# A hybrid convolutional trunk on eight cores: how its first x and weights are loaded and its first two normalisations ordered

## The chip, the cores and the metric

The kernel runs on the 8 NeuronCores of one Trainium2 chip. Each core computes one prompt sequence and 16 of the 128 sample sequences; no core waits for another. The time is in device microseconds, from the launch to the end of the slowest core; runs are compared by their medians. Of the profiled execution there are also the spans of the cores, from the first to the last instruction of each.

## The reference

One layer of a decoder trunk, with d_model 1024. Each core has 2048 prompt tokens and 128 sample tokens. Cut to what matters here:

```
h  = rmsnorm(x, g_mix)                       # x * rsqrt(mean(x*x) + eps) * g
z  = h @ w_in                                # 1024 -> 5 * 512 columns
b_gate, c_gate, v, glu_val, glu_gate = split(z, 5)
y_a = b_gate * dwconv3(c_gate * v)           # short gated convolution
u   = glu_val * sigmoid(glu_gate)            # GLU
y_b = silu(layernorm(dwconv31(u) + bias))    # Conformer convolution
x  = x + concat(y_a, y_b) @ w_out
h2 = rmsnorm(x, g_ffn)
x  = x + (silu(h2 @ w_gate) * (h2 @ w_up)) @ w_down
y  = rmsnorm(x, g_final)
```

The last inputs of both convolutions are outputs too. All is in float32.

## The kernel before

**Tiling.** Tokens are columns, channels are rows of 128. The tokens of a core are cut into two groups of 1024 and 1152, and each group into three blocks: 256, 384 and 384 columns in the first group, three of 384 in the second. A block of x has eight tiles of 128 channels, `dc` = 0 to 7, that lie one after the other in a row of `xin`. Weights come in slabs of 128 x 2048 (1 MB) into four slots, `wsl`. The GLU has four slabs, j = 0 to 3, each with the columns of value and gate for 128 channels.

**The first stage.** For each block: eight squares of x on ScalarE (ACT, L493), eight matmuls with a matrix of 1/1024 that sum them over channels and spread the mean over all rows (TensorE, L329), logarithm and exponential that make the reciprocal root (ACT, L514 and L517, in `root`), and eight products x * g * root on VectorE (`apply_h`, L675) that give the normalised columns `hT`. A GLU unit (j, block) is eight matmuls for the value and eight for the gate (L349), a sigmoid of the gate on ACT (L601) and a product of both on VectorE (`glu`, L703). `glu_units` (L109) gives the twelve units of a group in the order in which TensorE, ACT and VectorE all take them. In the first group it is (0,0), (1,0), (2,0), (0,1), (1,1), (2,1), (3,0), (3,1) and then (0,2) to (3,2).

**What sets the order.** Each engine has a program of its own, written out by hand, and does its instructions in that order; semaphores carry the waits (`w.wait_ge(*after(...))`). ACT holds one set of functions at a time: logarithm and exponential are in one, the sigmoid in another, and `table` (L471) loads a set where it changes. In the first group ACT does the squares and the root of block 0, loads the sigmoid set, squares half of block 1 ahead of the sigmoid of unit 0 and half ahead of that of unit 1; ahead of that of unit 2 it loads the first set, does the root of block 1 and loads the sigmoid set again. It squares block 2 ahead of the sigmoid of unit 4, and its root, with two loads, stands ahead of that of unit 5. TensorE sums block 1 after unit 1 and block 2 after unit 5. VectorE makes the columns of block 0 first, those of block 1 after the product of unit 2 and those of block 2 after that of unit 5. Squares go round through NSQ slots of `sq`; a square waits until the matmul (or, later in the kernel, the sum on GpSimd) that reads the slot's last tenant is done. Matmul results go round through six of the eight PSUM banks, a unit taking two.

**Loads.** GpSimd (POOL) issues all weights through its queue (q0, with software descriptors). In the first group it also issues x: the two halves of block 0, each followed by one half of slab 0, then slab 1, the two halves of block 1, slab 2, the two halves of block 2, slab 3. A slab's first use waits for it by `slab_in`; slab 0 has a second semaphore, `slab_half`, for its first half. SyncE (SP) issues through the hardware queue (q1): the parameters `par`, and then, when x has all landed, the mask, the taps of the long convolution and the histories of the short one. Later x, for the second group and for the residual, comes through SP as well.

**The rest.** After the twelve units of a group come the C and V columns, the two convolutions, the output projection, the second normalisation and the feed-forward part in two halves. Four further slabs are issued as slots come free.

Of the kernel before, what the change touches and what calls it, by code (L numbers as in the profile page):

```python
# [28 lines left out]
NSQ = 7  # L29
# [79 lines left out]
def glu_units(g):  # L109

    if g == 0:
        return [(0, 0), (1, 0), (2, 0), (0, 1), (1, 1), (2, 1), (3, 0), (3, 1)] + [(j, 2) for j in range(4)]
    return [(j, 0) for j in range(4)] + [(j, bi) for j in range(4) for bi in range(1, NB)]
# [39 lines left out]
class Waits:  # L153
# [23 lines left out]
    + ["slab_half"]  # L177
# [16 lines left out]
def build_nc():  # L194
# [19 lines left out]
    with ExitStack() as es:  # L214
# [64 lines left out]
        def x_load(g, bi, dc):  # L279

            return 2 * bi + dc // 4
# [11 lines left out]
        def pe_program(e, after):  # L293
# [38 lines left out]
            def unit(n, m, kcs, src, g, name, key, bi, freed_by, ready, mw=2, free=False):  # L332

                n0, n1 = GROUPS[g][3][bi]
                if n is None:
                    w.wait_ge(*after("head_in", g))
                    weights = head
                else:
                    if n == 0:
                        w.wait_ge(*after("slab_half"))  # L340
                    else:
                        w.wait_ge(*after("slab_in", n))
                    weights = wsl[:, n % NSLOT, :]
                k = bank((name, *key, bi), (freed_by, *key, bi))
                for kc in range(kcs):
                    w.wait_ge(*after(*ready(bi, kc)))
                    if n == 0 and kc == 4:
                        w.wait_ge(*after("slab_in", 0))
                    mm = e.matmul(ps[:, k, 0:n1 - n0], weights[:, (kc * mw + m) * 128:(kc * mw + m + 1) * 128],  # L349
                                  src(bi, kc), start=(kc == 0), stop=(kc == kcs - 1))  # L350
                done = [(name, *key, bi)] + ([("slab", n)] if free else [])
                stage = {"val": "mm_glu", "gate": "mm_glu", "c": "mm_cv", "v": "mm_cv", "b": "mm_b", "out": "mm_out",
                         "fg": "mm_ffn", "fu": "mm_ffn", "down": "mm_down"}[name]
                mm.then_inc(sem[stage], hit(stage, *done))
# [52 lines left out]
            for g in range(NG):  # L407
# [5 lines left out]
                for i, (j, bi) in enumerate(glu_units(g)):  # L413
# [4 lines left out]
                    if g == 0 and i in (1, 5):  # L418
                        stat(0, "n1", 1 if i == 1 else 2)
# [41 lines left out]
        def act_program(e, after):  # L461
# [110 lines left out]
            for dc in range(8):  # L572
                square(0, "n1", dc, 0)
            root(0, "n1", 0, bcr)
            for g in range(NG):
                last_g = g == NG - 1
                table("sigmoid_and_others")
                for i, (j, bi) in enumerate(glu_units(g)):
                    n0, n1 = GROUPS[g][3][bi]
                    if g == 0 and i == 0:  # L580
                        for dc in range(4):
                            square(0, "n1", dc, 1)
                    if g == 0 and i == 1:
                        for dc in range(4, 8):
                            square(0, "n1", dc, 1)
                    if g == 0 and i == 2:
                        root(0, "n1", 1, bcr)
                        table("sigmoid_and_others")
                    if g == 0 and i == 4:
                        for dc in range(8):  # L590
                            square(0, "n1", dc, 2)
# [72 lines left out]
        def dve_program(e, after):  # L664
            w = Waits(e)

# [169 lines left out]
            e.memset(cvh[:, :, :], 0.0).then_inc(sem["init_done"], hit("init_done", ("cv0",)))  # L836
            for dc in range(8):
                apply_h(0, "n1", 0, dc)
            for g in range(NG):
                last_g = g == NG - 1  # L840
                S = GROUPS[g][2]
                for i, (j, bi) in enumerate(glu_units(g)):
                    glu(g, j, bi)
                    if g == 0 and i == 2:
                        for dc in range(8):
                            apply_h(0, "n1", 1, dc)
# [127 lines left out]
        def pool_program(e, after):  # L974
# [10 lines left out]
            def load_first_x(bi, h):  # L985

                n0, n1 = GROUPS[0][3][bi]
                at, n = BLOCK_AT[0, bi], n1 - n0
                name = "x_in0_%d" % (2 * bi + h)
                e.dma_start(out=row(xin, 0, bi, 4 * h, 4), in_=x_d[:, at + 4 * h * n:at + 4 * (h + 1) * n]).then_inc(  # L990
                    sem[name], hit(name, ("x_in", 0, 2 * bi + h), by=16))

# [45 lines left out]
            for k, name, ev in ((0, "slab_half", ("slab_half",)), (1, "slab_in0", ("slab_in", 0))):  # L1038
                load_first_x(0, k)
                e.dma_start(out=wsl[:, 0, 1024 * k:1024 * k + 1024], in_=w8_d[0][:, 1024 * k:1024 * k + 1024]).then_inc(  # L1040
                    sem[name], hit(name, ev, by=16))
            load_slab(1)
            for h in range(2):
                load_first_x(1, h)
            load_slab(2)
            for h in range(2):
                load_first_x(2, h)
            load_slab(3)
# [44 lines left out]
        def sp_program(e, after):  # L1093
            w = Waits(e)

            def load_x(g):

                for bi, (n0, n1) in enumerate(GROUPS[g][3]):
                    at, n = BLOCK_AT[g, bi], n1 - n0
                    for b in under(g, bi):  # L1100
                        w.wait_ge(*after("fu", g - 1, 1, 10, b))
                    for h in range(2):
                        i = 2 * bi + h
                        name = "x_in%d_%d" % (g, i)
                        e.dma_start(out=row(xin, g, bi, 4 * h, 4), in_=x_d[:, at + 4 * h * n:at + 4 * (h + 1) * n]).then_inc(
                            sem[name], hit(name, ("x_in", g, i), by=16))
# [49 lines left out]
            w.wait_ge(*after("x_in", 0, 5))  # L1156
# [46 lines left out]
        def after(*ev):  # L1203
            return event[ev]
# [169 lines left out]
```

## Time and profile before

| | |
|---|---|
| time, median of 3 runs | 857.99 us (857.77 to 858.61) |
| the profiled execution: its own time | 858.79 us |
| the profiled execution: span of the slowest core (core 5) | 857.1 us |
| spans of the eight cores | 851.9 to 857.1 us |
| TensorE busy on that core | 824.7 us, 96% of the span |
| VectorE, ScalarE, GpSimd busy | 370.8, 245.6, 141.1 us |
| chain that ended last: TensorE's share | 90% |
| of it, matmuls of L349 | 77% |
| a slab of 1 MB, from issue to landing (median of 69) | 6.3 us |

The first four rows are the metric and what one execution adds to it. A busy TensorE is not one at its peak: a matmul that waits inside the engine, or one at the lower clock, counts as busy too. The page's row of 40 slices has TensorE at 3 tenths in the first slice (21 us) and at 8 in the second, and at 9 in all others but the last; that is why the first two slices are read closely below.

### The profile page before, as it was taken

Reading aid. Unit: us, or ns where it says so; the run is one execution under the profiler, and the core shown is the slowest. Engines: PE = TensorE matmul, PEld = TensorE weight load, DVE = VectorE, ACT = ScalarE, POOL = GpSimd, SP = SyncE. Lnnn points to the kernel's source line nnn. Section 1 sums busy time; section 2 is a strip of 40 time slices with the busy share of each in tenths; the row PEclk is TensorE's granted clock in tenths of the full one; section 3 lists DMA queues with packets and bytes.
Section 4 is the critical chain, followed back from the end, with each engine's and each line's share of the span. In section 5 each row is a group of like instructions: output and inputs, shape, how many; then the busy total and the mean of one; then the engine's idle time right before and its main releaser. Section 6 shows DMA issues by size and latency. Waiting matters only on the chain.

```text
span 857.1 us, 14153 instructions; the slowest of 8 cores (851.9 to 857.1 us)
## 1 busy us (share of the span) xinstructions
PE 824.7 (96%) x4920; PEld 816.5 (95%) x4920; DVE 370.8 (43%) x689; ACT 245.6 (29%) x493; POOL 141.1 (16%) x199
## 2 busy tenths in 40 slices
PE   3899999999999999999999999999999999999994
PEld 3789999999999999999999999999999999999994
DVE  1237858662222322122776968773222222211236
ACT  3432336531110011125552326641111001111232
POOL 2003000620000000004400101450000000000342
PEclk9889999999999999999999999999999999999997
DMA  8519736654434544349439964562332353342605
GB/s 251 163 46 329 172 111 204 213 168 148 148 102 135 179 151 148 132 123 321 162 108 327 277 176 148 197 197 77 120 132 75 129 180 125 122 148 73 199 20 202
DMA packets 33716, 138.02 MB, mean 161 GB/s; under 512 B 3936, under 2 KB 14624, under 8 KB 24544
## 3 DMA queue, kind: packets, MB, share of 16 engines
q0 software_dynamic: 18352, 104.41, 37.8%
q1 hardware_dynamic: 15008, 31.92, 12.4%
q8 instruction: 42, 0.69, 0.3%
q10 hardware_dynamic: 288, 0.79, 0.2%
q14 instruction: 26, 0.21, 0.1%
HBM read 118.88 MB, written 10.03 MB: 150 GB/s over the span
## 4 chain that ended last, share of the span: by engine, by line
PE 90%; DMA 5%; DVE 2%; issue 1%; ACT 1%; POOL 0%; DVEq 0%; ACTq 0%; POOLq 0%; SPq 0%
PE ps L349 77%; PE ps L368 5%; PE ps L384 5%; DMA cbuf<-shist_in 2%; DMA wsl<-w 1%; PE ps L329 1%; DMA xin<-xT 1%; DMA X<-xT 1%; DVE X L682 1%; ACT L471 0%; PE ps L397 0%; PE ps L393 0%; DVE yfT L752 0%; ACT sq L493 0%; DVE hT L675 0%
## 5 line engine op out<-in xcount | busy, mean ns | idle before, releaser
L349 PE MATMUL ps<-hT,wsl 128*128 128x384 f32 (+1 forms) x2976 | 505.8, 330 | 7.2 <-DVE hT L675 6.0
L349 PEld LDWEIGHTS ps<-hT,wsl 128*128 128x128 f32 x2976 | 496.9, 191 | 12.9 <-issue 12.1
L349 PE MATMUL ps<-yfT,wsl 128*128 128x384 f32 (+1 forms) x1176 | 193.4, 324 | 1.3 <-DMA wsl<-w 1.3
L349 PEld LDWEIGHTS ps<-yfT,wsl 128*128 128x128 f32 x1176 | 191.2, 188 | 1.5 <-issue 1.5
L822 DVE TENSOR_TENSOR yfT<-ps,tmp 128x384 fp32r<-128x384 f32 (+1 forms) x132 | 70.5, 535 | 260.7 <-PE ps L349 257.5
L640 ACT ACTIVATE tmp<-ps 128x384 f32<-128x384 f32 (+1 forms) x132 | 62.2, 475 | 358.7 <-PE ps L349 358.6
L983 POOL DMA_DIRECT2D wsl<-w x69 | 38.2, 554 | 478.7 <-PE ps L349 478.7
L828 DVE TENSOR_TENSOR X<-X,ps 128x384 f32<-128x384 f32 (+1 forms) x96 | 50.5, 531 | 108.3 <-PE ps L349 80.4
L493 ACT ACTIVATE sq<-X 128x384 fp32r<-128x384 f32 (+1 forms) x96 | 47.1, 505 | 72.1 <-DVE X L828 49.0
L1028 POOL TENSOR_TENSOR cvp<-cvp,sq 128x384 f32<-128x384 f32 (+1 forms) x48 | 48.0, 1008 | 28.0 <-ACT sq L493 26.1
L983 POOL DMA_DIRECT2D wsl<-wd x28 | 14.9, 532 | 170.6 <-PE ps L349 170.6
L368 PE MATMUL ps<-cbuf,yfT 128*128 128x416 f32 (+1 forms) x216 | 36.1, 323 | 0.3 <-DVE cbuf L728 0.3
L675 DVE SCALAR_TENSOR_TENSOR hT<-xin,par,bcr 128x384 fp32r<-128x384 f32 (+1 forms) x48 | 28.5, 662 | 18.3 <-ACT bcr L517 18.3
L368 PEld LDWEIGHTS ps<-cbuf,yfT 128*128 128x128 f32 x216 | 34.8, 188 | 0.8 <-issue 0.6
L695 DVE TENSOR_TENSOR yfT<-maskt,wct 128x1152 fp32r<-128x1152 f32 x24 | 32.0, 1353 | 3.4 <-PE ps L368 3.2
L814 DVE TENSOR_TENSOR X<-X,ps 128x384 f32<-128x384 f32 (+1 forms) x48 | 24.4, 527 | 16.3 <-PE ps L349 14.1
L329 PE MATMUL ps<-sq,ones 128*128 128x384 f32 (+1 forms) x72 | 17.4, 358 | 13.1 <-ACT sq L493 11.8
L703 DVE TENSOR_TENSOR yfT<-ps,tmp 128x384 fp32r<-128x384 f32 (+1 forms) x24 | 12.6, 534 | 40.0 <-ACT tmp L601 39.6
L675 DVE SCALAR_TENSOR_TENSOR hT<-X,par,bcr 128x384 fp32r<-128x384 f32 (+1 forms) x48 | 28.0, 637 | 0.0
L329 PEld LDWEIGHTS ps<-sq,ones 128*128 128x128 f32 x72 | 13.5, 199 | 14.3 <-issue 14.1
L752 DVE SCALAR_TENSOR_TENSOR yfT<-cvp,par,yfT 128x768 fp32r<-128x768 f32 (+9 forms) x40 | 25.1, 662 | 0.8
L682 DVE SCALAR_TENSOR_TENSOR X<-X,par,bcm 128x384 f32<-128x384 f32 (+1 forms) x48 | 25.3, 589 | 0.0
(59 smaller groups left out, 439.2 us busy)
## 6 DMA issues: line engine op xcount, KB each, us to landing
wsl<-w POOLq DMA_DIRECT2D x69, 1024.0 KB, 6.3
wsl<-wd POOLq DMA_DIRECT2D x28, 704.0 KB, 4.6
X<-xT SPq DMA_DIRECT2D x10, 768.0 KB, 8.5
xin<-xT SPq DMA_DIRECT2D x6, 768.0 KB, 13.9
yT<-X SPq DMA_DIRECT2D x10, 384.0 KB, 2.4
xin<-xT POOLq DMA_DIRECT2D x4, 768.0 KB, 18.8
yT<-X SPq DMA_DIRECT2D x4, 768.0 KB, 11.7
hT<-wd POOLq DMA_DIRECT2D x4, 704.0 KB, 11.2
```

The source lines that it names most:

```text
L329: e.matmul(ps[:, k, 0:n1 - n0], ones[:, :], sq[:, sq_of.get((g, which, dc, bi), 0), 0:n1 - n0], start=(dc == begin), stop=(dc == 7)).then_ ...
L349: mm = e.matmul(ps[:, k, 0:n1 - n0], weights[:, (kc * mw + m) * 128:(kc * mw + m + 1) * 128], src(bi, kc), start=(kc == 0), stop=(kc == kc ...
L368: mm = e.matmul(ps[:, k, 0:cols], cw[q][:, m, :], U4[:, u4_slot(j), q, HIST - m:HIST - m + cols], start=(m == 0), stop=(m == NM - 1))
L384: mm = e.matmul(ps[:, k, 0:n1 - n0], weights[:, kc * 128:(kc + 1) * 128], yfT[:, kc, n0:n1], start=(kc == 0), stop=(kc == 10))
L493: e.activation(sq[:, s, 0:n1 - n0], src, AF.Square).then_inc(sem["sq_done"], hit("sq_done", ("sq", g, which, dc, bi)))
L640: e.activation(tmp[:, t, 0:n1 - n0], ps[:, bank_of["fg", g, hf, c, bi], 0:n1 - n0], AF.Silu).then_inc(sem["silu_done"], hit("silu_done", ( ...
L675: e.scalar_tensor_tensor(row(hT, g, bi, dc), src, pc(gcol + dc), bcr[:, n0:n1], ALU.mult, ALU.mult).then_inc(sem["h_done"], hit("h_done", ...
L682: e.scalar_tensor_tensor(row(X, g, bi, dc), row(X, g, bi, dc), pc(P_GFIN + dc), bcf[:, n0:n1], ALU.mult, ALU.mult).then_inc(sem["o_done"], ...
L822: e.tensor_tensor(yfT[:, c, n0:n1], ps[:, bank_of["fu", g, hf, c, bi], 0:n1 - n0], tmp[:, t, 0:n1 - n0], ALU.mult).then_inc(sem["f_done"], ...
L828: e.tensor_tensor(row(X, g, bi, dc), row(X, g, bi, dc), ps[:, bank_of["down", g, hf, dc, bi], 0:n1 - n0], ALU.add).then_inc(sem["x_done"], ...
L983: e.dma_start(out=wsl[:, n % NSLOT, 0:cols], in_=src).then_inc(sem[name], hit(name, ("slab_in", n), by=16))
L1028: e.tensor_tensor(mine if dc == 6 else total, before, mine, ALU.add).then_inc(sem["sum_done"], hit("sum_done", ("sum", g, which, dc, bi)))
```

## The change

- **Loads.** x of the first group goes to SP's queue: after the parameters, block 0 in one piece of 1 MB, blocks 1 and 2 in halves, and behind them, without a wait, mask, taps and histories. POOL issues the four GLU slabs whole, one after the other. The semaphore `slab_half` is gone.
- **Squares.** NSQ goes from 7 to 9. Three of the first eight squares, dc = 2, 5 and 7, are made on VectorE (`first_square`, a product of x with itself), ahead of the columns of block 0; they take their slots in the same round and have a semaphore of their own, `sqv_done`.
- **Roots.** ACT does the squares and roots of blocks 0 and 1 before it loads the sigmoid set. Block 2 is squared half ahead of the sigmoid of unit 2 and half ahead of that of unit 3; its root stays ahead of that of unit 5.
- **Units.** (2,0) moves behind (1,1). TensorE sums half of block 1 after unit 0 and half after unit 1, and block 2 after unit 4. VectorE makes the columns of block 1 right behind those of block 0, ahead of the product of unit 0.

```diff
 NT = 4
-NSQ = 7
+NSQ = 9
+FIRST_ON_VECTOR = (2, 5, 7)
 NU4 = 3
...
     if g == 0:
-        return [(0, 0), (1, 0), (2, 0), (0, 1), (1, 1), (2, 1), (3, 0), (3, 1)] + [(j, 2) for j in range(4)]
+        return [(0, 0), (1, 0), (0, 1), (1, 1), (2, 0), (2, 1), (3, 0), (3, 1)] + [(j, 2) for j in range(4)]
     return [(j, 0) for j in range(4)] + [(j, bi) for j in range(4) for bi in range(1, NB)]
...
-    + ["slab_half"]
+    + ["sqv_done"]
...
-            return 2 * bi + dc // 4
+            return 2 * bi + (dc // 4 if (g, bi) != (0, 0) else 0)
...
                 else:
-                    if n == 0:
-                        w.wait_ge(*after("slab_half"))
-                    else:
-                        w.wait_ge(*after("slab_in", n))
+                    w.wait_ge(*after("slab_in", n))
                     weights = wsl[:, n % NSLOT, :]
...
                     w.wait_ge(*after(*ready(bi, kc)))
-                    if n == 0 and kc == 4:
-                        w.wait_ge(*after("slab_in", 0))
                     mm = e.matmul(ps[:, k, 0:n1 - n0], weights[:, (kc * mw + m) * 128:(kc * mw + m + 1) * 128],
...
                             stat(g - 1, "fin", b, 7 * i, 6 + i)
-                    if g == 0 and i in (1, 5):
-                        stat(0, "n1", 1 if i == 1 else 2)
+                    if g == 0 and i < 2:
+                        stat(0, "n1", 1, 4 * i, 4 * i + 3)
+                    if g == 0 and i == 4:
+                        stat(0, "n1", 2)
                 for j in range(4):
...
             for dc in range(8):
-                square(0, "n1", dc, 0)
+                if dc in FIRST_ON_VECTOR:
+                    square_slot((0, "n1", dc, 0), ("stat", 0, "n1", dc, 0))
+                else:
+                    square(0, "n1", dc, 0)
             root(0, "n1", 0, bcr)
+            for dc in range(8):
+                square(0, "n1", dc, 1)
+            root(0, "n1", 1, bcr)
             for g in range(NG):
...
                     n0, n1 = GROUPS[g][3][bi]
-                    if g == 0 and i == 0:
-                        for dc in range(4):
-                            square(0, "n1", dc, 1)
-                    if g == 0 and i == 1:
-                        for dc in range(4, 8):
-                            square(0, "n1", dc, 1)
-                    if g == 0 and i == 2:
-                        root(0, "n1", 1, bcr)
-                        table("sigmoid_and_others")
-                    if g == 0 and i == 4:
-                        for dc in range(8):
+                    if g == 0 and i in (2, 3):
+                        for dc in range(4 * i - 8, 4 * i - 4):
                             square(0, "n1", dc, 2)
...
+            def first_square(dc):
+                n0, n1 = GROUPS[0][3][0]
+                w.wait_ge(*after("x_in", 0, x_load(0, 0, dc)))
+                e.tensor_tensor(sq[:, sq_of[0, "n1", dc, 0], 0:n1 - n0], row(xin, 0, 0, dc), row(xin, 0, 0, dc), ALU.mult).then_inc(
+                    sem["sqv_done"], hit("sqv_done", ("sq", 0, "n1", dc, 0)))
+
             def apply_h(g, which, bi, dc):
...
             e.memset(cvh[:, :, :], 0.0).then_inc(sem["init_done"], hit("init_done", ("cv0",)))
+            for dc in FIRST_ON_VECTOR:
+                first_square(dc)
             for dc in range(8):
                 apply_h(0, "n1", 0, dc)
+            for dc in range(8):
+                apply_h(0, "n1", 1, dc)
             for g in range(NG):
...
                     glu(g, j, bi)
-                    if g == 0 and i == 2:
-                        for dc in range(8):
-                            apply_h(0, "n1", 1, dc)
                     if g == 0 and i == 5:
...
-            def load_first_x(bi, h):
-
-                n0, n1 = GROUPS[0][3][bi]
-                at, n = BLOCK_AT[0, bi], n1 - n0
-                name = "x_in0_%d" % (2 * bi + h)
-                e.dma_start(out=row(xin, 0, bi, 4 * h, 4), in_=x_d[:, at + 4 * h * n:at + 4 * (h + 1) * n]).then_inc(
-                    sem[name], hit(name, ("x_in", 0, 2 * bi + h), by=16))
-
             def load_history(g, j):
...
-            for k, name, ev in ((0, "slab_half", ("slab_half",)), (1, "slab_in0", ("slab_in", 0))):
-                load_first_x(0, k)
-                e.dma_start(out=wsl[:, 0, 1024 * k:1024 * k + 1024], in_=w8_d[0][:, 1024 * k:1024 * k + 1024]).then_inc(
-                    sem[name], hit(name, ev, by=16))
-            load_slab(1)
-            for h in range(2):
-                load_first_x(1, h)
-            load_slab(2)
-            for h in range(2):
-                load_first_x(2, h)
-            load_slab(3)
+            for n in range(NSLOT):
+                load_slab(n)
             for g in range(NG):
...
                     at, n = BLOCK_AT[g, bi], n1 - n0
-                    for b in under(g, bi):
+                    for b in under(g, bi) if g else ():
                         w.wait_ge(*after("fu", g - 1, 1, 10, b))
...
                         name = "x_in%d_%d" % (g, i)
-                        e.dma_start(out=row(xin, g, bi, 4 * h, 4), in_=x_d[:, at + 4 * h * n:at + 4 * (h + 1) * n]).then_inc(
-                            sem[name], hit(name, ("x_in", g, i), by=16))
+                        d0, rows = (4 * h, 4) if (g, bi) != (0, 0) else (0, 8)
+                        if (g, i) != (0, 1):
+                            e.dma_start(out=row(xin, g, bi, d0, rows), in_=x_d[:, at + d0 * n:at + (d0 + rows) * n]).then_inc(
+                                sem[name], hit(name, ("x_in", g, i), by=16))
...
             e.dma_start(out=par[:, :], in_=par_d[:, :]).then_inc(sem["par_in"], hit("par_in", ("par_in",), by=16))
-            w.wait_ge(*after("x_in", 0, 5))
+            load_x(0)
             e.dma_start(out=mask[:, :], in_=mask_d[:, :]).then_inc(sem["mask_in"], hit("mask_in", ("mask_in",), by=16))
...
```

## Rows read from the trace of the kernel before

**Rows 1.** View of the cores: span and mean granted TensorE clock of each.

```profile
core 5: 857.1 us, clock 0.986
core 6: 851.9 us, clock 0.992
```

**Rows 2.** Waits of TensorE, core 5: us in total, times, longest us.

```profile
PE ps L349 <- DVE hT L675: 6.0, 3, 3.3
```

**Rows 3.** Timeline of ScalarE (ACT), core 5: start us, us, instruction, idle before, releaser.

```profile
12.51 1.33 ACT L493 ACTIVATE sq<-xin 128x256 fp32r<-128x256 f32 x4 [4.48 <-DMA xin<-xT]
14.70 0.47 ACT L514 ACTIVATE bcr<-ps,epsb 128x256 f32<-128x256 f32 x1 [0.85 <-PE ps L329]
...
19.14 1.77 ACT L493 ACTIVATE sq<-xin 128x384 fp32r<-128x384 f32 x4 [2.16 <-DMA xin<-xT]
21.61 0.38 ACT L601 ACTIVATE tmp<-ps 128x256 f32<-128x256 f32 x1 [0.70 <-PE ps L349]
...
23.75 0.53 ACT L493 ACTIVATE sq<-xin 128x384 fp32r<-128x384 f32 x1 [0.52 <-PE ps L329]
...
24.57 1.28 ACT L471 ACT_TABLE_LOAD   x1
25.86 0.58 ACT L514 ACTIVATE bcr<-ps,epsb 128x384 f32<-128x384 f32 x1
...
37.04 0.49 ACT L601 ACTIVATE tmp<-ps 128x384 f32<-128x384 f32 x1 [8.29 <-PE ps L349]
...
63.78 0.49 ACT L601 ACTIVATE tmp<-ps 128x384 f32<-128x384 f32 x1 [2.28 <-PE ps L349]
66.55 0.49 ACT L601 ACTIVATE tmp<-ps 128x384 f32<-128x384 f32 x1 [2.28 <-PE ps L349]
```

**Rows 4.** Timeline of ScalarE, core 6.

```profile
62.33 0.49 ACT L601 ACTIVATE tmp<-ps 128x384 f32<-128x384 f32 x1 [2.28 <-PE ps L349]
```

**Rows 5.** Timeline of TensorE, core 5.

```profile
16.48 7.00 PE L349 MATMUL ps<-hT,wsl 128*128 128x256 f32 x32 [1.94 <-DVE hT L675]
...
24.70 2.06 PE L349 MATMUL ps<-hT,wsl 128*128 128x256 f32 x16
30.02 13.28 PE L349 MATMUL ps<-hT,wsl 128*128 128x384 f32 x48 [3.26 <-DVE hT L675]
43.14 1.56 PE L329 MATMUL ps<-sq,ones 128*128 128x384 f32 x8
...
50.20 17.03 PE L349 MATMUL ps<-hT,wsl 128*128 128x384 f32 x71 [0.79 <-DVE hT L675]
```

**Rows 6.** Timeline of VectorE, core 5.

```profile
29.27 4.32 DVE L675 SCALAR_TENSOR_TENSOR hT<-xin,par,bcr 128x384 fp32r<-128x384 f32 x8
```

**Rows 7.** Stretches, core 5: PE, PEld, DVE, ACT, POOL busy, clock, DMA, GB/s.

```profile
31.75:38.58 6.83, 6.83 (x19) 5.76 (x20) 2.39 (x5) 1.54 (x4) 0.00 (x0) 0.50 0.15 48
52.23:59.06 6.83, 6.75 (x19) 6.05 (x20) 2.88 (x6) 0.49 (x1) 0.53 (x1) 0.50 0.00 0
```

**Rows 8.** The same view, from the span's start.

```profile
0.00:10.00 10.00, 1.47 (x4) 1.15 (x4) 0.56 (x5) 2.62 (x5) 6.19 (x15) 1.00 0.74 122
10.00:15.00 5.00, 1.47 (x4) 1.15 (x4) 0.00 (x0) 1.64 (x5) 0.00 (x0) 1.00 1.05 393
15.00:25.00 10.00, 8.52 (x43) 7.75 (x44) 3.96 (x10) 6.50 (x14) 0.00 (x0) 1.00 1.01 335
```

**Rows 9.** DMA queues, 387 to 390 us: packets, MB, share of 16 engines.

```profile
q1 hardware_dynamic: 83, 0.45, 63.8%
q0 software_dynamic: 66, 0.37, 41.3%
```

**Rows 10.** DMA queues and issues, 382 to 385 us: KB, us to landing.

```profile
q1 hardware_dynamic: 140, 0.80, 94.9%
...
wsl<-wd POOLq DMA_DIRECT2D x1, 704.0 KB, 11.9
```

**Rows 11.** Groups of instructions by form, VectorE: busy us, mean ns, idle before.

```profile
L797 DVE TENSOR_TENSOR tmp<-yfT,bcm 128x256 f32<-128x256 f32 x4 | 1.7, 416 | 0.0
```

## The prediction

> **What bounds the kernel now.** I read the spans of the cores first, because the time is that of the slowest core. Core 5 has 857.1 us and core 6 has 851.9 us, on the same program [rows 1]. Then I asked where TensorE waits. Over the whole span it waits 6.0 us, in three places, for normalised columns (hT, L675 on VectorE) [rows 2]. No wait in that view is longer in total but the one for the first squares, before its first real work. So after its beginning the kernel is bound by TensorE, and what the beginning loses is lost for good. Two cores show this: the last of the twelve GLU sigmoids starts at 66.55 us on core 5 [rows 3] and at 62.33 us on core 6 [rows 4]. From there to the end it is 857.1 - 66.55 = 790.5 us on the one and 851.9 - 62.33 = 789.6 us on the other. The change touches what lies ahead of that sigmoid, so I forecast when it comes and carry the difference to the end unchanged.
>
> TensorE's timeline on core 5 [rows 5] shows the three stalls. The first GLU unit (two groups of eight matmuls, a value and a gate) starts at 16.48. Three units of 256 columns are done at 24.70 + 2.06 = 26.76, then nothing runs until 30.02 (3.26 us). The chain of ACT instructions says why [rows 3]: after the last square of block 1 (23.75) come a sigmoid, a table load (1.28 us), logarithm, exponential, a second table load and another sigmoid, and VectorE makes the columns of block 1 only at 29.27 [rows 6]. The same happens to block 2: (0,2) starts at 50.20 after 0.79 idle, so (3,0) and (3,1) ended at 49.41 [rows 5]. The first eight matmuls after each stall then follow VectorE's pace, 4.32 / 8 = 0.54 us each [rows 6], where a full-speed unit of 16 takes 66.55 - 63.78 = 2.77 us, or 0.17 each [rows 3].
>
> The table by stretches shows the rest of the price: after both stalls the granted clock is at 0.50, its 1.2 GHz level, for 6.83 us, with 19 matmuls in each [rows 7]. From 49.41 to the last sigmoid, four units of 2.77 (11.1 us) take 17.1 us. So the second stall costs **6.0 us** with its pacing and its clock.
>
> **The change part by part**, on core 5's own clock.
>
> *The first loads.* Now x and slab 0 go in halves through one queue. When x block 0 is complete, three halves of 0.52 MB and the parameters have been moved, 1.60 MB. By the table of stretches 1.22 MB are moved in the first 10 us and 393 GB/s after that [rows 8]: 1.60 MB is reached at 11.0 us, and the squares start at 12.51 [rows 3], 1.5 us later, which I take as what the slowest of the 16 DMA engines adds. With two queues, x block 0 (1.05 MB) travels beside slab 0 (1.05 MB, rows as long). If they alternate row by row, both are in at 2.13 MB, 12.3 us, and the squares start at **13.9 us**, 1.4 later than now. That two queues alternate so is shown at 387 to 390 us, where the hardware queue moved 83 packets and the software queue 66 [rows 9]. At 382 to 385, though, a slab issued by POOL got nothing while the hardware queue moved 140 packets; the slab took 11.9 us to land [rows 10]. A queue with a head start can thus hold the engines for some 3 to 4 us, in which these move about 0.7 MB at the start's pace (1.22 MB in the 7 us after the first issue and its delay). Here both queues begin together: SP has one small load to issue first, POOL none. Bounds from those rows: x block 0 whole before any slab, 1.08 MB, 9.1 + 1.5 = 10.6 us; or POOL's queue alone for its 4 us, 2.83 MB, 14.1 + 1.5 = 15.6 us. I take the middle, because neither has the head start.
>
> The Trainium skill's page "DMA: Bandwidth & Descriptors" (Queues, rings and completion order) says that each DMA engine takes turns between the queues it has work for, packet by packet. By that rule alone the start is at 13.9 us and neither bound occurs; the trace agrees from 387 us on and not at 382 to 385.
>
> *Squares on two engines.* Before, four squares stand after the last landing, 12.51 to the logarithm at 14.70, 2.19 us. Afterwards there are five on ACT, at 0.33 us each, and three on VectorE beside them. The trace has no square on VectorE; the nearest row, a product of two SBUF tiles of 256 columns, takes 0.416 us [rows 11], so three take 1.25 against ACT's 1.67. From nothing up to 0.56 us each they stay hidden. They wait for x block 0, and behind them on VectorE stand only the columns that need the root anyway. One more square and one more sum than now stand after the landing: 2.19 + 0.5 = 2.7 us. To the first matmul it is 16.48 - 14.70 = 1.78 as before. First unit at 13.9 + 2.7 + 1.8 = **18.4**, 1.9 later.
>
> *Both roots first, unit order.* (0,0) takes 21.5 - 16.48 = 5.1 us (its sigmoid starts at 21.61 [rows 3]): ends 23.5. Four sums 0.8, (1,0) 2.0, four sums 0.8: 27.1. That needs the second half of block 1. It lands when x has moved 2.62 MB in 384 rows and the slabs 384 rows, 3.15 MB: 5.77 MB; 3.19 are moved by 15 us and 335 GB/s after [rows 8], so 22.7 + 1.8 for the slowest engine = 24.5. Its four squares (1.77 us for four [rows 3]), the last sum and the root bring the first matmul 4.6 us later, 29.1. By TensorE's own path: logarithm 27.2, then 1.78 plus 0.3 for the longer tiles (0.58 against 0.47 us for the logarithm [rows 3]): 29.4. The later counts: (0,1) starts at **29.4**, against 30.02, but with (2,0) still to do, 2.06 us. So this part alone loses 1.4 us; gone are two table loads and two sigmoids from the chain, and what is late next is x and the half-speed start.
>
> *Through block 1.* I let the clock fall as it does now, since the idle time (2.3 us) and the pacing remain: (0,1) 37.04 - 30.02 = 7.0, ends 36.4. (1,1) 3.3 as now (both units after the sigmoid of (0,1) take 6.1 until 43.14, the second at full speed), 39.7; (2,0) 2.06, 41.8; eight sums 1.56, 43.4; (2,1) 2.77; (3,0) 2.06; (3,1) 2.77: **51.0**.
>
> *The second stall.* Block 2's sums end at 43.4. ACT loads its table (to 43.6), logarithm and exponential (to 44.8), table again (46.1), sigmoid of (2,1) and its product (47.3); then VectorE makes the first column at 47.9 and the eighth at 51.6. TensorE needs the first at 51.0 and the eighth 1.2 later. All is covered, by 0.6 us at the tightest, because three units instead of two now stand behind the sums. Four units at 2.77: 62.1, where the last sigmoid starts at 66.55 now: **-4.4 us**.
>
> *What costs nothing, and its cover.* The first two sigmoids queue behind the second root, and their products behind block 1's columns; unit (1,1) needs that bank at 36.4, and the product is out at 33.5. Sigmoids 2 and 3 queue behind block 2's squares, whose x lands when all 8.4 MB are in, 30.6 + 1.8 = 32.4; the sigmoid is due at 36.4. Each us beyond that cover would delay TensorE by a us. Mask, taps and histories now go behind x on SP without a wait; the taps' first use is after unit 9, past 50 us. Nine slots instead of seven remove the wait of 0.52 us at 23.75 [rows 3]; later squares lie beside a busy TensorE, so from 0 to -0.5 us; I take 0.
>
> *Sum.* 858.79 (the profiled execution, of which 857.1 is span) - 4.4 = 854.4. The median of the runs shown is 857.99, 0.8 lower; from it the sum is 853.6. I say **853.8**.
>
> **Rivals.** In 1, 2 and 4 the two queues don't run side by side as the change says.
> 1. *SP's queue gets the engines first* (as at 382 us). It then holds them through block 0: squares at 10.6, the second half of block 1 at 21.4 (1.05 MB earlier in the order); everything 3.3 earlier, 850.5. For it: rows 10. Against: there the hardware queue had been running already. Chance 0.13.
> 2. *POOL's slab gets them first*, for 4 us: squares at 15.6, the second half of block 1 at 26.6 and (0,1) at 31.2, 1.8 later: 855.6. For it: POOL issues without anything in front, SP behind one load. Chance 0.17.
> 3. *The second half of x block 1 straggles* when both queues load all engines: 28 instead of 24.5 makes (0,1) start at 32.6, 3.2 later: 857.0, no change. For it: landing lagged by 1.5 to 1.8 us with one queue already. Chance 0.10.
> 4. *Slower: all four slabs go ahead of x*, because POOL has them queued at once. x block 0 is complete after 5.25 MB, 21.2 + 1.5 = 22.7, 8.8 later: 862.6. It decides from squares at 13.9 + 4.4 = 18.3 on. Against: the alternation of rows 9. Chance 0.10.
>
> **How the numbers follow.** The forecast has 0.50. Its own range is 852.1 to 854.7: down 1.7 if the clock doesn't fall at the first stall ((0,1) then takes 4.3 + 1.4 and (1,1) 2.77), up by half of rival 2. Between 850.4 (rival 1) and 858.0 (past rival 3) lie about 8 to 9 in 10. What can be told from no change is 0.2%, 1.7 us: faster means under 856.3. That holds for the forecast, rival 1 and 0.13 of rival 2 (which ends 0.7 us under that line): 0.76. Same is the other 0.04 of it and 0.09 of rival 3: 0.13. Slower is rival 4 and the last 0.01 of rival 3: 0.11.
>
> **What would show it.** After, block 0's eight squares on core 5 start together near 13.9 us on two engines; (0,1) starts near 29.4 before (2,0); no idle time of TensorE ahead of (0,2) and no half clock there; last GLU sigmoid near 62 us on the slowest core, and 790 us from there to the end. I'd be wrong if squares start past 18 us, if (0,1) starts past 33, or if a stall stays at block 2.

## The result, and the profile after

The changed kernel takes **851.55 us** (median of five runs) against 857.99: a ratio of **0.9917, interval 0.9903 to 0.9932**. Two of the five runs were slowed on one die or both and are left out of the ratio, which is therefore not the quotient of the two medians; the other three took 850.12 to 851.55. The forecast was 853.8, with 852.1 to 854.7 as its own range. The profiled execution is the one of 851.55. The view of the cores, where before had [rows 1]:

```profile
core 5: 850.0 us, clock 0.991
core 6: 849.6 us, clock 0.992
```

Core 5 is again the slowest, so it can be read line against line. First ScalarE's timeline (start, us, instruction, idle before, releaser), where before had [rows 3]:

```profile
9.01 1.64 ACT L491 ACTIVATE sq<-xin 128x256 fp32r<-128x256 f32 x5 [6.67 <-DMA xin<-xT]
11.87 0.47 ACT L512 ACTIVATE bcr<-ps,epsb 128x256 f32<-128x256 f32 x1 [1.21 <-PE ps L330]
...
20.84 1.77 ACT L491 ACTIVATE sq<-xin 128x384 fp32r<-128x384 f32 x4 [3.11 <-DMA xin<-xT]
24.20 0.58 ACT L512 ACTIVATE bcr<-ps,epsb 128x384 f32<-128x384 f32 x1 [1.60 <-PE ps L330]
...
48.08 0.49 ACT L596 ACTIVATE tmp<-ps 128x384 f32<-128x384 f32 x1 [2.39 <-PE ps L345]
51.31 0.49 ACT L596 ACTIVATE tmp<-ps 128x384 f32<-128x384 f32 x1 [2.74 <-PE ps L345]
...
59.63 0.49 ACT L596 ACTIVATE tmp<-ps 128x384 f32<-128x384 f32 x1 [2.28 <-PE ps L345]
```

The last GLU sigmoid starts at 59.63 instead of 66.55, 6.9 us earlier; from there it is 850.0 - 59.63 = 790.4 us to the end, where before had 790.5. So nearly all of the gain, 6.9 of 7.1 us on this core, lies ahead of that sigmoid. VectorE and TensorE there, where before had [rows 6] and [rows 5]:

```profile
9.02 1.10 DVE L665 TENSOR_TENSOR sq<-xin 128x256 fp32r<-128x256 f32 x3 [7.20 <-DMA xin<-xT]
12.95 3.25 DVE L676 SCALAR_TENSOR_TENSOR hT<-xin,par,bcr 128x256 fp32r<-128x256 f32 x8 [2.84 <-ACT bcr L515]
25.57 4.32 DVE L676 SCALAR_TENSOR_TENSOR hT<-xin,par,bcr 128x384 fp32r<-128x384 f32 x8 [9.36 <-ACT bcr L515]
```

```profile
15.92 3.75 PE L345 MATMUL ps<-hT,wsl 128*128 128x256 f32 x16 [4.21 <-DVE hT L676]
...
20.75 2.65 PE L345 MATMUL ps<-hT,wsl 128*128 128x256 f32 x16
...
26.33 12.75 PE L345 MATMUL ps<-hT,wsl 128*128 128x384 f32 x48 [2.23 <-DVE hT L676]
38.91 1.56 PE L330 MATMUL ps<-sq,ones 128*128 128x384 f32 x8
40.31 21.95 PE L345 MATMUL ps<-hT,wsl 128*128 128x384 f32 x133
```

Three things stand in these. Block 0 of x is there at 9.0, not at 12.5. The first unit starts at 15.92, although its columns begin at 12.95. The releaser named is a column, but what held the unit was slab 0, which was issued at 1.55 and landed 14.1 us later, at 15.65 (five of the other cores name that slab, with up to 4.0 us of waiting). And from 40.31 on the timeline shows no idle time ahead of (0,2), where [rows 5] had 0.79. The table of stretches, where before had [rows 7] (PE, PEld, DVE, ACT, POOL busy; clock, DMA share, GB/s):

```profile
28.74:35.57 6.83, 6.71 (x20) 6.14 (x20) 2.37 (x6) 2.41 (x6) 0.00 (x0) 0.50 0.41 136
52.12:58.95 6.83, 6.83 (x41) 6.83 (x40) 3.67 (x5) 0.98 (x2) 1.18 (x3) 1.00 0.83 242
```

One stretch of 6.83 us at 1.2 GHz is left, after the first stall, with 20 matmuls. Where the second one was, 41 matmuls go through instead of 19. Last the DMA queues (packets, MB, share of 16 engines), from 0 to 7 us and, in the second fence, from 8 to 20:

```profile
q1 hardware_dynamic: 244, 0.85, 61.8%
```

```profile
q0 software_dynamic: 298, 2.20, 54.9%
q1 hardware_dynamic: 310, 1.68, 46.5%
```

POOL issued slab 0 at 1.55, SP its first x at 1.49. Up to 7 us only SP's queue moved anything (144 of its 244 packets are the parameters, the other 100 are rows of block 0); from 8 us on both queues moved about as many rows, of 8 KB and 6 KB. The forecast had them alternate from the first byte.

### The profile page after: what moved, and what is told of

Same layout as the page of the kernel before. It is cut to its first block, busy times and chain, and to the rows that moved or that the text cites. A ratio compares the mean times of both kernels' runs of the same rounds, so it can differ in the third digit from the quotient of the medians.

```text
span 850.0 us, 14133 instructions; the slowest of 8 cores (846.0 to 850.0 us)
## 1 busy us (share of the span) xinstructions
PE 819.7 (96%) x4920; PEld 813.9 (96%) x4920; DVE 372.8 (44%) x692; ACT 240.9 (28%) x488; POOL 136.4 (16%) x192
## 4 chain that ended last, share of the span: by engine, by line
PE 94%; DVE 2%; DMA 2%; issue 1%; ACT 1%; DVEq 0%; POOL 0%; SPq 0%; ACTq 0%; POOLq 0%
PE ps L345 81%; PE ps L364 5%; PE ps L380 5%; PE ps L330 2%; DMA xin<-xT 1%; DMA wsl<-w 1%; DVE X L683 1%; DVE hT L676 0%; PE ps L393 0%; PE ps L389 0%; DVE yfT L753 0%; ACT sq L491 0%; DVE X L815 0%; ACT bcr L512 0%; POOL sq L1022 0%
## 5 line engine op out<-in xcount | busy, mean ns | idle before, releaser
L676 DVE SCALAR_TENSOR_TENSOR hT<-X,par,bcr 128x384 fp32r<-128x384 f32 (+1 forms) x48 | 29.4, 664 | 0.0
L704 DVE TENSOR_TENSOR yfT<-ps,tmp 128x384 fp32r<-128x384 f32 (+1 forms) x24 | 12.5, 533 | 26.7 <-ACT tmp L596 26.3
```

Of the source, the lines that this page charges most:

```text
L676: e.scalar_tensor_tensor(row(hT, g, bi, dc), src, pc(gcol + dc), bcr[:, n0:n1], ALU.mult, ALU.mult).then_inc(sem["h_done"], hit("h_done", ...
```

## Experiments

Each ratio is to the kernel before, run on the same chip beside the experiment. The medians of that kernel were 857.65 us for experiments 1 to 4, 859.65 for 5 to 8 and 858.18 for 9 to 12, so the times of different groups are not set against each other, only their ratios.

**1 and 2. Is it the order or the loads?** `order_only` is the changed kernel with the loads of before (POOL issues x in halves, slab 0 in halves); `loads_only` is the kernel before with the loads of the change.

```diff
# order_only, against the changed kernel; loads_only has the reverse, against the kernel before
-            for n in range(NSLOT):
-                load_slab(n)
+            for k, name, ev in ((0, "slab_half", ("slab_half",)), (1, "slab_in0", ("slab_in", 0))):
+                load_first_x(0, k)
...
-            load_x(0)
+            w.wait_ge(*after("x_in", 0, 5))
```

> The change's order (roots, units, three squares on VectorE, nine slots) with the loads of before: x in POOL's queue, slab 0 in halves. Theory A, the gain is the order's: squares of block 0 end as late as before (12.5 us on the slowest core), first unit near 16.0, (0,1) near 27.2, no stall at block 2, last GLU sigmoid near 60.5: 852.5 us, ratio to before 0.9935 (0.992 to 0.995). Rival B, the gain is the loads': with x as late as before the stalls come back, and no more than a quarter of the gain stays: ratio 0.998 or above.

> The kernel before with the change's loads alone (x by SP's queue, slabs whole by POOL's); all eight squares on ACT, seven slots, old order. Theory A: x block 0 lands near 9 us, but slab 0 near 15.8, so the first unit starts at 15.9 instead of 16.5 on the slowest core; both stalls stay with their half clock: 0.5 to 1.5 us gained, 857.0 us, ratio 0.9988 (0.998 to 1.000). Rival B: 3 us or more gained, ratio 0.9965 or below.

Measured: the order alone 852.42 us, **0.9939** (0.9925 to 0.9952); the loads alone 858.80, **1.0022** (0.9998 to 1.0046). TensorE of `order_only`, core 1, and in the second fence of `loads_only`, core 0:

```profile
14.86 5.03 PE L352 MATMUL ps<-hT,wsl 128*128 128x256 f32 x16 [1.87 <-DVE hT L683]
...
28.53 11.88 PE L352 MATMUL ps<-hT,wsl 128*128 128x384 f32 x48 [2.23 <-DVE hT L683]
...
41.65 18.63 PE L352 MATMUL ps<-hT,wsl 128*128 128x384 f32 x110
```

```profile
14.71 3.75 PE L342 MATMUL ps<-hT,wsl 128*128 128x256 f32 x16 [3.56 <-DVE hT L668]
...
30.55 13.62 PE L342 MATMUL ps<-hT,wsl 128*128 128x384 f32 x48 [2.36 <-DVE hT L668]
...
51.38 5.00 PE L342 MATMUL ps<-hT,wsl 128*128 128x384 f32 x10 [0.78 <-DVE hT L668]
```

With the order alone the second stall is gone: from 41.65 on the timeline shows no idle time. With the loads alone the first unit starts at 14.71 instead of 16.48, and nothing comes of it: (0,1) and (0,2) start no earlier than before (30.55 and 51.38 here, 30.02 and 50.20 on core 5 before), with idle time ahead of them. An early first unit was worth nothing there, because the next stall stands behind a chain that it doesn't shorten. I had expected 0.3% more of the loads (0.9988).

**3. The squares on VectorE and the slots.** All eight first squares on ACT, seven slots.

```diff
-NSQ = 9
-FIRST_ON_VECTOR = (2, 5, 7)
+NSQ = 7
+FIRST_ON_VECTOR = ()
```

> The changed kernel with all eight first squares on ACT and seven slots. Theory A: the squares end some 1.0 us later, but slab 0 lands 2.3 us after the columns are there, so the first unit starts where it does now (15.9 us on core 5): ratio to before as the change's, 0.992 (within 0.001). Rival: the squares' end counts: 1.0 us slower than the change, 0.9932.

Measured: 851.79 us, 0.9931 (0.9918 to 0.9944). The interval of the whole change holds it: this part is worth something between nothing and 0.15%, and the times can't tell what. The traces show no gain where it should pass: (0,1) starts between 24.80 and 26.22 on the eight cores here, between 24.74 and 26.96 in the change.

**4. The unit order.** (2,0) back to the third place.

```diff
-        return [(0, 0), (1, 0), (0, 1), (1, 1), (2, 0), (2, 1), (3, 0), (3, 1)] + ...
+        return [(0, 0), (1, 0), (2, 0), (0, 1), (1, 1), (2, 1), (3, 0), (3, 1)] + ...
```

> The changed kernel with (2,0) as the third unit again, as before the change. Theory A: (0,1) is then the fourth unit and needs the PSUM banks of the first, whose product stands behind block 1's columns on VectorE: it starts near 30.2 instead of 26.3 us, with (2,0) done (2.06 us): 1.8 us slower than the change, ratio to before 0.994. Rival C: (2,0) fills the idle 2.2 us ahead of (0,1) and the clock stays up: 2 to 4 us faster than the change, 0.988 to 0.990.

Measured: 850.13 us, **0.9911** (0.9898 to 0.9924). TensorE, then VectorE, on the slowest core, 6:

```profile
26.34 2.65 PE L345 MATMUL ps<-hT,wsl 128*128 128x256 f32 x16 [2.35 <-DMA wsl<-w]
30.36 7.71 PE L345 MATMUL ps<-hT,wsl 128*128 128x384 f32 x32 [1.37 <-DVE yfT L704]
```

```profile
25.45 4.32 DVE L676 SCALAR_TENSOR_TENSOR hT<-xin,par,bcr 128x384 fp32r<-128x384 f32 x8 [9.32 <-ACT bcr L515]
```

The start of (0,1) on this core is where I expected it, 30.36, but the sign of the result was wrong. I had missed two things. By the time that (2,0) is done and the first bank is free, VectorE has finished all of block 1's columns (29.77), so (0,1) no longer goes at VectorE's pace; on six of the eight cores (cores 6 and 7 are the exceptions) it follows (2,0) without a gap. And the clock falls for less: on this core and two others for 6.83 us as in the change, on four for 3.41, on core 7 not at all (its mean granted clock is 0.995). The rival's 2 to 4 us missed as well.

**5. Which queue gets the engines?** SP's x waits for the parameters, and so is issued at 3.0 us.

```diff
+            w.wait_ge(*after("par_in"))
             load_x(0)
```

> The changed kernel with SyncE's first load of x held back until the 30 KB of parameters are in (about 3 us), so that GpSimd's slab 0, issued at 1.6, has the engines first. Theory H (whichever queue is moving first keeps the engines, and the change gained its early x by SyncE's head start): slab 0 lands at 10 to 12, x block 0 behind or with it at 13 to 15, first square at 13 to 15 instead of 9.0, first unit at about 18.4 as the prediction had it, 2.5 later than the changed kernel: about 854.0, ratio to before 0.9955. Rival P (SyncE's queue is served first whenever it has work): x moves 1.5 later and nothing else, first square at 10.5, first unit at 16.5 to 17.5: about 852.5, ratio 0.9935.

Measured: 857.43 us, **0.9977** (0.9965 to 0.9988). DMA queues of core 2, 0 to 7 us, and ScalarE and TensorE of that core:

```profile
q0 software_dynamic: 92, 0.75, 55.1%
q1 hardware_dynamic: 144, 0.03, 2.9%
```

```profile
16.69 1.65 ACT L491 ACTIVATE sq<-xin 128x256 fp32r<-128x256 f32 x5 [14.35 <-DMA xin<-xT]
```

```profile
21.26 5.03 PE L345 MATMUL ps<-hT,wsl 128*128 128x256 f32 x16 [1.87 <-DVE hT L676]
```

The picture is mirrored: 1.5 us of waiting on SP, and the first square comes 7.7 us later than on core 5 of the change. (The 144 packets are the parameters.) So it is not the kind of queue that counts, as the rival had it; the queue that moves first keeps the engines for its whole first transfer. The theory's ratio, 0.9955, was 1.9 us short: I had let both land together, but the second one shares the engines row for row for nearly all its bytes.

**6 and 7. Slab 0 in halves**, so that the first unit can start on the first half; once in the change, once with the unit order of experiment 4.

```diff
+            for k, name, ev in ((0, "slab_half", ("slab_half",)), (1, "slab_in0", ("slab_in", 0))):
+                e.dma_start(out=wsl[:, 0, 1024 * k:1024 * k + 1024], in_=w8_d[0][:, 1024 * k:1024 * k + 1024]).then_inc(
+                    sem[name], hit(name, ev, by=16))
```

> The changed kernel with slab 0 loaded in two halves with a signal each, the first four steps of the first unit waiting for the first half alone. Theory W (the first unit waits for slab 0 only): columns are there from 13.0, first unit at 13.2 to 14.0 instead of 14.2 to 15.9, but its second half and slab 1 land as before and the sums of block 1 start at most 0.9 earlier, so the last sigmoid comes 0.5 earlier: about 851.0, ratio 0.9912. Rival X (x block 1 decides from here on): first unit early, unit (0,1) at the same 26.3, ratio 0.9917 as the change. Rival Q (one load more on the queue costs landing time): first half no earlier than 14, slab 1 0.5 later, ratio 0.9925.

> The changed kernel with slab 0 in two halves and (2,0) as the third unit as in the kernel before. Theory W (gains of both parts add, as they lie in different places): old unit order gave 0.9911, 0.6 below the change, and the halves another 0.5 where the third unit doesn't wait for slab 2: slab 2 lands at 26.3 there and is what the third unit waits for, so the halves give nothing more: 850.1, ratio 0.9911. Rival A (they add): 849.6, ratio 0.9905. Rival Q (the extra load delays slab 2): 850.8, ratio 0.992.

Measured: 854.92 us, **0.9950** (0.9938 to 0.9962), and 855.07, 0.9950 (0.9937 to 0.9962): slower than without. The queues from 9 to 15 us on core 5, `slab0_halves` first, then the change, and TensorE's (1,0) of `slab0_halves`:

```profile
q1 hardware_dynamic: 181, 1.02, 58.7%
q0 software_dynamic: 182, 0.68, 43.2%
```

```profile
q0 software_dynamic: 146, 1.07, 54.9%
q1 hardware_dynamic: 143, 0.79, 46.2%
```

```profile
24.38 2.98 PE L352 MATMUL ps<-hT,wsl 128*128 128x256 f32 x16 [2.08 <-DMA wsl<-w]
```

In both the queues move row for row. A half slab has rows of 4 KB, and so POOL's queue gets 0.68 MB instead of 1.07 in the same 6 us. Slab 1 comes last in line, and (1,0) starts at 24.38 instead of 20.75. That is rival Q, with 3.6 us where I had said 0.5. Block 1 of x gains by it (its second half is squared at 18.84, not 20.84), but the logarithm then waits 8.13 us for sums that stand behind (1,0): here the slabs set the time, not x.

**8. The second stall.** The sums of block 2 one unit later.

```diff
-                    if g == 0 and i == 4:
+                    if g == 0 and i == 5:
```

> The changed kernel with the sums of block 2 behind the sixth unit instead of the fifth, so that two units and not three lie between them and unit (0,2). Theory S (the second stall went because a third unit covers the way from the sums to the columns, which took 7.1 from the start of the sums in the kernel before): two units of 2.1 and 2.7 and the sums of 1.4 cover 6.2, so 0.8 to 0.9 of stall is back in front of (0,2), and with it a second stretch of 6.8 at half clock that costs 3.4: 851.6 + 4.2 = 855.7, ratio 0.9973; if the clock doesn't fall, 852.4, 0.9926. Rival E (the second stall went because all of block 1 is earlier): no stall, no second stretch, 0.9917.

Measured: 855.69 us, **0.9959** (0.9945 to 0.9972), between theory S's two figures and away from rival E's. Stretches of core 1, the slowest:

```profile
46.00:52.00 6.00, 5.05 (x20) 3.17 (x19) 5.34 (x11) 1.25 (x3) 0.00 (x0) 1.00 0.00 1
52.12:55.53 3.41, 3.41 (x13) 3.41 (x12) 0.48 (x2) 0.49 (x1) 0.53 (x1) 0.50 0.00 0
```

0.95 us of idle time are back, and behind them 3.41 us at half clock (on seven of the eight cores), half of what the theory had. (0,1) starts at 26.44 here, 26.33 on core 5 of the change, and the last sigmoid at 63.46 against 59.63 there, 3.8 later. One unit between sums and columns is worth that.

**9 to 12. Can the first stall go too?** On another chip, side by side: the change, experiment 4's unit order, and each with only block 0 of x on SP's queue and all else on POOL's in the order of need.

```diff
-            for n in range(NSLOT):
-                load_slab(n)
+            load_slab(0)
+            load_slab(1)
+            for h in range(2):
+                load_first_x(1, h)
+            load_slab(2)
...
```

> The changed kernel itself, beside the next three on one chip, so that unit order and queues stand as two by two. It took 0.9917 of the kernel before; on this chip again 0.9917, within 0.001, or theory Z (the difference of 1.4 us to the kernel with the old unit order was one of chips): its distance to that kernel here is under 0.5.

> The changed kernel with (2,0) as the third unit, on the chip of the run before. Theory O (the old order gains, as the third unit fills the wait for the columns of block 1 and the clock falls shorter): 1.0 to 1.5 below the changed kernel, ratio to before 0.990 to 0.991. Theory Z: the same within 0.5, ratio 0.9917.

> The changed kernel with only block 0 of x on SyncE's queue, the rest on GpSimd's alone in the order of need: slab 0, slab 1, x block 1, slab 2, x block 2, slab 3. Theory Q (slab 0 came late since it shared the engines with x block 1; alone it lands at 11.5): first square at 9.0, first unit at 13.0 with its columns, slab 1 by 15, x block 1 by 20 to 21 as now since the bytes ahead of it are the same 4.5 MB, unit (0,1) at 25.5 to 26.3, so 0.0 to 0.8 earlier: 850.8 to 851.5, ratio 0.9909 to 0.9917. Rival R (one queue alone moves faster than two side by side: 390 against 330 GB/s): x block 1 by 18, (0,1) at 23, 848.2, ratio 0.988. Rival S (one queue alone is slower as its issues follow each other): x block 1 at 23, 853.5, 0.994.

> The same loads with (2,0) as the third unit. Slab 2 now lies ahead of x block 2, so it lands at 23.5 to 24 instead of 26.3. Theory Q: (2,0) at 24, (0,1) at 27 instead of 30.4 when the first product has freed its bank: 2 to 3 us below the kernel with the old order and the changed loads, ratio 0.9875 to 0.989. Rival N (x block 1 sets the time, not slab 2): as that kernel within 0.5, 0.9905 to 0.9911. Rival S: slower than it by 2.

| ratio to before (interval) | two queues | block 0 ahead, then one queue |
|---|---|---|
| new unit order | 0.9937 (0.9924 to 0.9949) | 0.9927 (0.9914 to 0.9939) |
| old unit order | 0.9914 (0.9899 to 0.9929) | 0.9940 (0.9927 to 0.9954) |

TensorE and ScalarE of `x0_ahead`, core 6:

```profile
13.82 5.03 PE L345 MATMUL ps<-hT,wsl 128*128 128x256 f32 x16 [1.87 <-DVE hT L676]
...
24.53 0.94 PE L330 MATMUL ps<-sq,ones 128*128 128x384 f32 x4
27.70 11.81 PE L345 MATMUL ps<-hT,wsl 128*128 128x384 f32 x48 [2.23 <-DVE hT L676]
```

```profile
20.77 1.77 ACT L491 ACTIVATE sq<-xin 128x384 fp32r<-128x384 f32 x4 [0.26 <-DMA xin<-xT]
```

Here slab 0 is in time, and the first unit follows its columns at 13.82. But the second half of block 1 is squared at 20.77, as in the change (20.84): the bytes ahead of it are the same. Its first half now lies behind two slabs and is squared at 18.75 instead of 15.96, so the sums and (1,0) come late on TensorE, and (0,1) starts at 27.70 on this core, between 25.41 and 28.11 on all. Theory Q had 25.5 to 26.3 for it; that the early first unit gives nothing was right, its ratio (0.9909 to 0.9917) was missed. Rival R is out: one queue alone moves 309 GB/s from 9 to 20 us here, not 390. The change itself came out at 0.9937 on this chip, outside the 0.001 around 0.9917 that I had allowed. With the old order as well, the columns of block 1 are made at 25.03 to 29.35 on core 6, and the first three products stand behind them on VectorE:

```profile
23.41 2.15 PE L345 MATMUL ps<-hT,wsl 128*128 128x256 f32 x16
29.95 8.27 PE L345 MATMUL ps<-hT,wsl 128*128 128x384 f32 x32 [4.38 <-DVE yfT L704]
```

Slab 2 came early enough, (2,0) ended at 25.56, and then TensorE waited 4.38 us for a product to free a PSUM bank. The forecast of 2 to 3 us was wrong, as VectorE's order wasn't in it. The kernel is 2.2 us slower than the one with two queues (0.9940 against 0.9914), as rival S said, though not because the loads were slow. Theory O holds: on this one chip the old unit order is 1.4 us below the change. Of all, the old unit order with the changed loads is lowest, 0.9911 and 0.9914; against 0.9917 and 0.9937 of the change that is 0.5 to 2 us. On the chip where both ran side by side the runs that the ratios use lie apart, 849.6 to 851.4 against 851.9 to 853.8.

## Why the prediction was right or wrong

The direction was right, and so were the mechanism of the larger part (the second stall) and the carry to the end. The time lies 0.6 us below the forecast's own range and nearer to rival 1's 850.5, and what the queues did was rival 1's, to which I gave 0.13.

| step, core 5 | forecast | measured |
|---|---|---|
| squares of block 0 | 13.9 | 9.01 |
| from there to the logarithm | 2.7 | 2.86 |
| first unit | 18.4 | 15.92 |
| second half of block 1 squared | 24.5 | 20.84 |
| (0,1) starts | 29.4 | 26.33 |
| (0,1) to the end of (2,0) | 12.4 | 12.6 |
| idle ahead of (0,2) | 0 | 0.12 (below) |
| last GLU sigmoid | 62.1 | 59.63 |
| from it to the end | 790.5 | 790.4 |

**The step that failed** is the first, "I take the middle, because neither has the head start". The two issues lie 0.06 us apart, yet SP's queue had the engines to itself up to 7 us. There was a head start, though a small one: SP's first row of x moves before 2.6 us in the change, and POOL's first row, with the engines free, came between 2.9 and 3.05 on core 2 of `x_after_par`, from an issue at 1.54. So the forecast went by what stands ahead of each issue, and not by when each queue moves its first row. Then x has moved its 2.62 MB when the slabs have moved 2.1, not 3.15: rival 1's 1.05 MB less in the order. Rival 1 had 21.4 for the second half of block 1 and 850.5 in all. Its squares were still too late, 10.6 against 9.01, as its pace was too slow: 1.14 MB had been moved by 8.0 us, where the bound had 1.08 at 9.1. What it had not is that slab 0 becomes the last arrival: with x at 9.0 the first unit could have started at 13.0, and it started at 15.92. What that cost is not shown. On core 5 TensorE then works without a gap up to the last sums, and the logarithm waits for them; the shortest such wait is core 2's, so an estimate from the two waits is 0.9 us (1.60 less 0.69):

```profile
22.61 0.58 ACT L512 ACTIVATE bcr<-ps,epsb 128x384 f32<-128x384 f32 x1 [0.69 <-PE ps L330]
```

No run takes slab 0 out of the way without delaying another load: `slab0_halves` delays slab 1, and `x0_ahead` the first half of block 1.

By the Trainium skill's page "DMA: Bandwidth & Descriptors" (Queues, rings and completion order) each engine takes turns between the queues and drains a whole packet, about 9 to 17 descriptors, before it switches. The prediction had taken a packet for one row, as the profile counts them. In this trace the first turn of each engine has eight rows of x and a closing entry of 4 bytes, nine in all, which the page's figure allows; so its rule leaves room for rival 1's order, where the prediction had it that neither bound occurs. The later turns are shorter: from 9 to 11 us the 16 engines together moved 44 rows of the one queue and 42 of the other, fewer than three of each per engine, and there the measurement decides.

```profile
q0 software_dynamic: 44, 0.36, 55.9%
q1 hardware_dynamic: 42, 0.26, 46.2%
```

**What is late next** was right: block 1's second half, its sum and root, then the columns. Of the two paths that the forecast had, 0.3 us apart, TensorE's own was the later again: the landing came 3.7 us earlier than forecast and (0,1) only 3.1, because the last sums stand behind (1,0) on TensorE (1.60 us of waiting ahead of the logarithm).

**The first stall's clock** stayed as I let it: 6.83 us, 20 matmuls. **The second stall** went as said, with 0.6 us of cover forecast. Measured there is nothing to spare, since from 48 to 50 us TensorE is idle for 0.12:

```profile
48.00:50.00 2.00, 1.88 (x11) 1.51 (x10) 2.00 (x5) 0.49 (x1) 0.00 (x0) 1.00 0.00 0
```

Experiment 8 tests this from the other side: with two units instead of three behind the sums, idle time and half clock are back. **The squares on VectorE** take 0.37 us each where I had 0.42 from [rows 11]; they hide behind ACT's five. **Rivals 2 to 4** did not come: on no core does POOL's queue move a row before 6.2 us. Experiment 5 shows that 1.5 us on SP would have been enough for rival 2, and at 0.9977 it costs about what I had given it (855.6 is 0.9972).

So of the 6.4 us in the medians, 5.2 come with the order alone (0.9939), and the loads add 0.0 to 0.2% (0.9917 and 0.9937), which lies within the intervals. That the wrong step moved the time so little is luck: it made block 0's squares 4.9 us too late in the forecast, and the time only 2.3.

## What to carry to other kernels

Ask of every early start what the next stall waits for: the first unit moved ahead by about 2 us in `loads_only` (against the kernel before) and in `x0_ahead` (against the change), and the start of (0,1) did not follow. Before you price two queues side by side, look which of them will move its first row first, and give it the first transfer alone, as it was here with 0.4 us between the first rows; after that the two moved row for row here, so the bytes go by the length of the rows, and a transfer cut into shorter rows loses against its neighbour. An idle wait that is followed by half clock costs more than its own length: one unit of work between producer and consumer was worth 3.8 us here, where the idle time was 0.95.

## What the runs showed of the hardware

A queue that began while the other's first transfer was moving got its first row only when that transfer was done, whichever of the two it was. In the change POOL's slab, issued at 1.55, has its first row between 7.0 and 7.2 us on core 5. The records of single rows show why: on each of the 16 engines the eight rows of block 0 and the 4-byte entry behind them go first, and the slab's first row starts 1 to 6 ns after that entry, on all eight cores, whenever that engine gets there (from 7.2 to 8.6 us on core 5). So the first transfer was taken whole, engine by engine, and a late arrival of the slab's descriptors, which would not follow each engine's own end, is not what set the moment. With SP's x issued at 3.03, its first row comes between 8.6 and 8.8 us on core 2; by 8.6 POOL's queue had moved 1.25 MB, all of slab 0 (1.05 MB) and some of slab 1. With the engines free, POOL's queue had its first rows by 3.0 us in the kernel before, on core 5. Why the engines alternate row for row afterwards and did not from the start is not shown.

Two queues together moved about as much as one: 323 GB/s from 8 to 20 us in the change, against 335 by one queue from 15 to 25 us (and 393 from 10 to 15) in the kernel before [rows 8] and 309 by one queue from 9 to 20 us in `x0_ahead`.
